# Gate and up matrices of each expert loaded as one 4 MB chunk instead of two of 2 MB

**Profile.** One profiled execution on the slowest core, in us unless ns is written; L12 is line 12 of the kernel. 1 busy time (PEld: TensorE's weight loads), 2 busy tenths in 40 slices (PEclk: granted clock), 3 DMA queues, 4 the chain that ended last, 5 costly groups with the idle time before them and its releaser, 6 DMA issues.

```text
span 1206.0 us, 15419 instructions
## 1 busy us (share of the span) xinstructions
PE 1107.6 (92%) x6470; PEld 519.9 (43%) x6470; DVE 268.1 (22%) x571; ACT 150.1 (12%) x326; POOL 27.4 (2%) x40
## 2 busy tenths in 40 slices
PE   8999999999999988888888888888888888888997
PEld 6887787543333333333333333333333333333336
DVE  1854235531111111111111111111111111111136
ACT  2012230210101000000000001000000000000033
POOL 2000000100000000000000000000000000000022
PEclk8999999999999999999999999999999999999999
DMA  9853535469999999999999999999999999999960
GB/s 301 301 173 105 210 121 198 174 260 425 424 432 427 428 430 429 428 427 431 427 428 430 429 428 427 432 427 428 430 429 428 427 432 427 428 429 428 426 283 35
DMA packets 52669, 439.60 MB, mean 364 GB/s; under 512 B 5003, under 2 KB 23971, under 8 KB 27556
## 3 DMA queue, kind: packets, MB, share of 16 engines
q1 hardware_dynamic: 52356, 438.19, 87.4%
q10 hardware_dynamic: 288, 1.05, 0.2%
HBM read 438.17 MB, written 1.05 MB: 364 GB/s over the span
## 4 chain that ended last, share of the span: by engine, by line
DMA 52%; PE 44%; DVE 2%; issue 1%; ACT 1%; SPq 0%; POOL 0%; POOLq 0%; DVEq 0%
DMA ring_low<-in_w_up 51%; PE bank L321 16%; PE bank L651 11%; PE bank L342 5%; PE bank L749 2%; PE bank L769 2%; PE bank L288 1%; PE bank L352 1%; PE bank L679 1%; PE bank L680 1%; PE bank L916 1%; DMA reg_c<-in_conv_w 1%; PE bank L795 0%; PE bank L329 0%; ACT wide L410 0%
## 5 line engine op out<-in xcount | busy, mean ns | idle before, releaser
L321 PE MATMUL bank<-ring_low,wide 128*64 128x512 f32 x2016 | 455.3, 596 | 57.4 <-DMA ring_low<-in_w_up 54.3
L321 PEld LDWEIGHTS bank<-ring_low,wide 128*64 128x64 f32 x2016 | 137.8, 136 | 355.9 <-issue 235.9
L342 PE MATMUL bank<-ring_high,wide 128*64 128x512 f32 x1024 | 226.8, 595 | 21.3 <-ACT wide L410 21.3
L342 PEld LDWEIGHTS bank<-ring_high,wide 128*64 128x64 f32 x1024 | 70.7, 137 | 155.9 <-issue 127.9
L387 DVE TENSOR_SCALAR wide<-bank 128x512 f32<-128x512 f32 x32 | 22.1, 692 | 460.5 <-PE bank L321 460.5
L651 PE MATMUL bank<-hnT,ring_low 128*128 128x256 f32 x512 | 115.3, 386 | 0.8 <-DVE hnT L1155 0.8
L651 PEld LDWEIGHTS bank<-hnT,ring_low 128*128 128x128 f32 x512 | 98.1, 193 | 16.0 <-issue 1.3
L391 DVE TENSOR_SCALAR wide<-bank 128x512 f32<-128x512 f32 x32 | 22.1, 692 | 225.3 <-PE bank L321 225.3
L288 PEld LDWEIGHTS bank<-sel,wide 128*128 128x128 bf16 x1536 | 54.1, 118 | 24.8 <-issue 24.3
L352 PE MATMUL bank<-wide 64*128 64x512 f32 x256 | 63.9, 616 | 0.0
L288 PE MATMUL bank<-sel,wide 128*128 128x64 bf16 x1536 | 57.4, 199 | 0.0
(11 more groups left out here) (215 smaller groups left out, 567.4 us busy)
## 6 DMA issues: line engine op xcount, KB each, us to landing
ring_high<-in_w_down SPq DMA_DIRECT2D x64, 2048.0 KB, 21.8
ring_low<-in_w_up SPq DMA_DIRECT2D x64, 2048.0 KB, 25.6
ring_low<-in_w_gate SPq DMA_DIRECT2D x62, 2048.0 KB, 24.4
ring_low<-in_w_in SPq DMA_DIRECT2D x18, 1024.0 KB, 8.8
wide<-in_w_o SPq DMA_DIRECT2D x2, 2048.0 KB, 13.0
ring_low<-in_w_ple_gate SPq DMA_DIRECT2D x4, 1024.0 KB, 17.2
ring_low<-in_w_attn_out SPq DMA_DIRECT2D x1, 2048.0 KB, 7.5
ring_low<-in_w_conv_out SPq DMA_DIRECT2D x1, 2048.0 KB, 9.1
```

What stands on the lines that cost most here:

```text
L321: last = nc.tensor.matmul(dst[n * 64:(n + 1) * 64, :], xT[:, GROUP * c + kk, :], at[:, col + n * HALF:col + (n + 1) * HALF], start=False, ...
L342: last = nc.tensor.matmul(bank_y[n * 64:(n + 1) * 64, :], hT[:, k % 4, (k // 4) * 64:(k // 4 + 1) * 64], ring_slot(slot)[:, kk * D + n * H ...
```

**Timings so far.**

| | before |
|---|---|
| median of 3 runs | 1208.47 us (1207.62 to 1209.38) |
| profiled execution, its own time | 1208.55 us |
| span of the profile | 1206.0 us |
| TensorE busy | 1107.6 us (92%) |
| matmuls of gate and up (L321) | 455.3 us busy, 57.4 us idle before them, 54.3 of it for DMA |
| matmuls of down (L342) | 226.8 us busy, 21.3 us idle before them |
| DMA over the span | 439.60 MB, 364 GB/s |
| share of the chain that ended last | DMA 52%, TensorE 44% |

**Computes.**

```python
N_EXPERTS, TOP_K, D_MODEL, EXPERT_FF = 32, 4, 1024, 1024
# h = h + MoE(rmsnorm(h)): top-4 of 32 experts, clamped SwiGLU, softmax over selected router logits
g = min(x @ w_gate[e] + b_gate[e], 7.0)
u = clip(x @ w_up[e] + b_up[e], -7.0, 7.0)
y = (g * sigmoid(1.702 * g) * (u + 1)) @ w_down[e] + b_down[e]
h = h + sum over the 4 chosen experts of weight * y
```

**Patch.** Gate and up become one chunk each: 4 MB, eight neighbouring rows (32 KB) per partition. Down keeps its two chunks of 2 MB. The ring has four slots in place of six, in the same SBUF. TensorE waits once for a whole gate or up matrix and releases it once. The features of the tokens are turned in groups of eight, which span both halves of a row of the residual, so the turns wait for both. The gate matrix ahead is still four tiles for each of the last two experts; they come from the new order of rows. The first expert's loads are reordered to fit the SBUF of the new slots, and the loads of the final gate matrix wait for the last expert's whole gate.

```diff
-    GROUP = 4
-    RING = 3 * 8 // GROUP
+    GROUP = 8
+    DOWN_GROUP = 4
+    RING = 4
...
         def ring_slot(c):
-            half = GROUP // 2
-            reg, first = (ring_low, c * half) if c * half < FRONT else (ring_high, c * half - FRONT)
-            return reg[:, first:first + half, :].rearrange("p s n -> p (s n)")
+            if c < 2:
+                return ring_low[:, 4 * c:4 * c + 4, :].rearrange("p s n -> p (s n)")
+            return ring_high[:, 2 * c - 4:2 * c - 2, :].rearrange("p s n -> p (s n)")
+
+        def chunk_rows(e, c):
+
+            if c < 2:
+                return (w_gate, w_up)[c][0, e].rearrange("(p k) n -> p (k n)", p=P)
+            return w_down[0, e, (c - 2) * HALF:(c - 1) * HALF, :].rearrange("(p k) n -> p (k n)", p=P)
...
-        def load_chunks(sp, i, e, first_chunk=0):
-            for c in range(first_chunk, RING):
+        def load_chunks(sp, i, e, kept=0):
+            for c in range(RING):
                 if not isinstance(i, int) or i > 0:
                     sp.wait_ge(s["chunk_used"], (i - 1) * RING + (c + 1))
-                rows = mats[c // PER_MAT][0, e, (c % PER_MAT) * ROWS:(c % PER_MAT + 1) * ROWS, :]
-                sp.dma_start(ring_slot(c), rows.rearrange("(p k) n -> p (k n)", p=P)).then_inc(chunk_dma[c], 16)
+                skip = 0 if c else kept * D
+                sp.dma_start(ring_slot(c)[:, skip:], chunk_rows(e, c)[:, skip:]).then_inc(chunk_dma[c], 16)
...
-            for c in range(PER_MAT):
-                slot = which * PER_MAT + c
-                if GROUP * c in place:
-                    pe.wait_ge(kept_dma, 16 * sum(len(pieces) for pieces in kept_gate.values()))
-                else:
-                    pe.wait_ge(chunk_dma[slot], (i + 1 - missed(before, slot)) * 16)
-                for kk in range(GROUP):
-                    at, col = place.get(GROUP * c + kk, (ring_slot(slot), kk * D))
-                    for n in range(2):
-                        last = nc.tensor.matmul(dst[n * 64:(n + 1) * 64, :], xT[:, GROUP * c + kk, :],
-                                                at[:, col + n * HALF:col + (n + 1) * HALF],
-                                                start=False, stop=c == PER_MAT - 1 and kk == GROUP - 1)
-                last.then_inc(s["chunk_used"], 1)
+            if place:
+                pe.wait_ge(kept_dma, 16 * sum(len(pieces) for pieces in kept_gate.values()))
+            pe.wait_ge(chunk_dma[which], (i + 1) * 16)
+            for k in range(KD):
+                at, col = place.get(k, (ring_slot(which), k * D))
+                for n in range(2):
+                    last = nc.tensor.matmul(dst[n * 64:(n + 1) * 64, :], xT[:, k, :],
+                                            at[:, col + n * HALF:col + (n + 1) * HALF],
+                                            start=False, stop=k == KD - 1)
+            last.then_inc(s["chunk_used"], 1)
...
-            for c in (4, 5):
-                load_first(c)
-            sp.wait_ge(s["block_done"], NB)
-            for c in (3, 0):
+            for c in (2, 3):
                 load_first(c)
             sp.wait_ge(s["silu_ready"], 1)
...
-            for c in [1, 2]:
-                if c == AO_SLOT // 2:
-                    sp.wait_ge(s["branch_a"], 1)
-                    sp.dma_start(p_sb, p[0, 0].rearrange("(t p) d -> p t d", p=P)).then_inc(p_dma, 16)
-                if c == CO_SLOT // 2:
-                    sp.wait_ge(s["branch_c"], 4)
-                    sp.dma_start(b_down_sb, b_down[0]).then_inc(bdown_dma, 16)
-                load_first(c)
+            sp.wait_ge(s["block_done"], NB)
+            sp.wait_ge(s["branch_a"], 1)
+            sp.dma_start(p_sb, p[0, 0].rearrange("(t p) d -> p t d", p=P)).then_inc(p_dma, 16)
+            load_first(0)
+            sp.wait_ge(s["branch_c"], 4)
+            sp.dma_start(b_down_sb, b_down[0]).then_inc(bdown_dma, 16)
+            load_first(1)
...
-                turn_rows(0, half, "h_mid", half + 1)
+                turn_rows(0, half, "h_mid", 2)
...
-            turn_rows(1, 0, "h_mid", 3)
+            turn_rows(1, 0, "h_mid", 4)
```

More of the change, by code:

```diff
@@ L48, in build_block @@
     BLK = 256
-    GROUP = 4
-    RING = 3 * 8 // GROUP
+    GROUP = 8
+    DOWN_GROUP = 4
+    RING = 4
     FRONT = 8
-    PER_MAT = RING // 3
     PLE_GROUP = 2
@@ L154, in build_block @@
         attn_sb = view(reg_c, 0, 1024, "p (k t) -> p k t", k=KA)
-        gains_in = [reg_c[0:KD // GROUP, 512:512 + GROUP * P], reg_a[0:KD // PLE_GROUP, 0:PLE_GROUP * P]]
+        gains_in = [reg_a[0:KD // GROUP, 1024:1024 + GROUP * P], reg_a[0:KD // PLE_GROUP, 0:PLE_GROUP * P]]
         p_sb = view(reg_c, 0, 512, "p (t d) -> p t d", t=NT)
@@ L183, in build_block @@
                      E - 1: [(0, 4, reg_e[:, 0:4096])]}
-        kept_chunks = {e: sum(tiles for _, tiles, _ in pieces) // GROUP for e, pieces in kept_gate.items()}
-        def missed(i, c):
-            return sum(e < i and c < n for e, n in kept_chunks.items())
+        kept_tiles = {e: sum(tiles for _, tiles, _ in pieces) for e, pieces in kept_gate.items()}
         ident = sb("ident", [P, P], F32)
@@ L268, in build_block @@
         w_in_k = w_in[0].rearrange("(k p) n -> p k n", p=P)
-        mats = [w_gate, w_up, w_down]
-        ROWS = D // PER_MAT
-        def load_chunks(sp, i, e, first_chunk=0):
-            for c in range(first_chunk, RING):
+        def load_chunks(sp, i, e, kept=0):
+            for c in range(RING):
                 if not isinstance(i, int) or i > 0:
                     sp.wait_ge(s["chunk_used"], (i - 1) * RING + (c + 1))
-                rows = mats[c // PER_MAT][0, e, (c % PER_MAT) * ROWS:(c % PER_MAT + 1) * ROWS, :]
-                sp.dma_start(ring_slot(c), rows.rearrange("(p k) n -> p (k n)", p=P)).then_inc(chunk_dma[c], 16)
+                skip = 0 if c else kept * D
+                sp.dma_start(ring_slot(c)[:, skip:], chunk_rows(e, c)[:, skip:]).then_inc(chunk_dma[c], 16)
         def pe_gather(pe, i, b):
@@ L300, in pe_gather_gates, with pe_expand @@
             last.then_inc(s["gathered"], 1)
-        def pe_expand(pe, i, b, which, kept=(), before=0):
+        def pe_expand(pe, i, b, which, kept=()):
             dst = bank_u if which else bank_g
@@ L328, in pe_turn @@
             for j in range(4):
-                last = nc.tensor.transpose(bank_u[:, j * P:(j + 1) * P], h_act[:, features(j)], ident[:])
+                last = nc.tensor.transpose(bank_u[:, j * P:(j + 1) * P], h_act[:, features(j, DOWN_GROUP)], ident[:])
             last.then_inc(s["turned"], 1)
@@ L335, in pe_down @@
             pe.wait_ge(s["gslot_ready"], prepared)
-            for c in range(PER_MAT):
-                slot = 2 * PER_MAT + c
+            for c in range(2):
+                slot = 2 + c
                 pe.wait_ge(chunk_dma[slot], (i + 1) * 16)
-                for kk in range(GROUP):
-                    k = GROUP * c + kk
+                for kk in range(DOWN_GROUP):
+                    k = DOWN_GROUP * c + kk
                     for n in range(2):
@@ L370, in dve_select @@
                 dve.wait_ge(s["gathered"], i - (back - 1))
-                dve.wait_ge(s["chunk_used"], (i - back) * RING + 2 * PER_MAT)
+                dve.wait_ge(s["chunk_used"], (i - back) * RING + 2)
             nc.vector.tensor_scalar(hot[:, b, :], expert_hot[:, bass.ds(e, 1)].broadcast_to([3 * E, SLOTS]), 1.0, None,
@@ L385, in dve_activate @@
         def dve_activate(dve, i):
-            dve.wait_ge(s["chunk_used"], i * RING + PER_MAT)
+            dve.wait_ge(s["chunk_used"], i * RING + 1)
             nc.vector.tensor_scalar(g_clip, bank_g[:, :], SWIGLU_LIMIT, None, ALU.min).then_inc(s["gclip_ready"], 1)
@@ L389, in dve_activate @@
             nc.vector.tensor_tensor(g_clip, g_clip, g_sig, ALU.mult).then_inc(s["gglu"], 1)
-            dve.wait_ge(s["chunk_used"], i * RING + 2 * PER_MAT)
+            dve.wait_ge(s["chunk_used"], i * RING + 2)
             nc.vector.tensor_scalar(u_clip, bank_u[:, :], SWIGLU_LIMIT, -SWIGLU_LIMIT, ALU.min,
@@ L479, in load_first @@
             def load_first(c):
-                rows = mats[c // PER_MAT][0, 0, (c % PER_MAT) * ROWS:(c % PER_MAT + 1) * ROWS, :]
-                sp.dma_start(ring_slot(c), rows.rearrange("(p k) n -> p (k n)", p=P)).then_inc(chunk_dma[c], 16)
+                sp.dma_start(ring_slot(c), chunk_rows(0, c)).then_inc(chunk_dma[c], 16)
             for n in range(FRONT, FRONT + 4):
@@ L519, in _ @@
                     sp.wait_ge(s[done], count)
-                    c, r = divmod(first_tile, GROUP)
-                    rows = w_gate[0, e, c * ROWS:(c + 1) * ROWS, :].rearrange("(p k) n -> p k n", p=P)
-                    sp.dma_start(place.rearrange("p (k n) -> p k n", n=D), rows[:, r:r + tiles, :]
+                    sp.dma_start(place, chunk_rows(e, 0)[:, first_tile * D:(first_tile + tiles) * D]
                                  ).then_inc(kept_dma, 16)
@@ L526, in _ @@
             for i in kept_gate:
```

(14 more changed lines are left out.)

**Effect.** Change in run time: +0.73%.

The change makes the kernel slower: 1216.66 us, the median of six runs (1215.48 to 1222.12), against 1208.49 us for the kernel before on the same chip (1207.62 to 1211.14). The ratio is 1.0073, with a 95% interval of 1.0053 to 1.0094. The profiled execution took 1216.76 us with a span of 1214.2 us, 8.2 us more than the span before.

The account below looks back on a forecast made before the run. The prediction took weight transfers as the bound where the change acts. Costs of 3.0, 3.4 and 0.3 us made +6.7; less 3.5 us for larger packets, net +3.2 us, giving 1211.7 us, range 1206.5 to 1216.0.

Parts of the forecast that it names:

- slower as the likeliest side: Whole kernel: slower by over 0.2% had chance 0.57, within 0.2% 0.31, faster by over 0.2% 0.12.
- The late start of the transfers: First expert's gate: the continuous stream waits for all of it, 254.55 instead of 251.31 us; 3.0 us with the ramp's loss.
- The products left behind the last landing: After the last bound up matrix lands, TensorE has 7.1 us of products left instead of 3.65; 3.4 us more.
- The estimate for the front: In the front, waiting for both halves of the residual adds 0.3 us.
- The saving by larger packets: Gate and up transfers: 32 KB packets save between perhaps nothing and near 5.8 us over 29 experts; taken as 3.5 us.
- 13 ns per packet: Weight transfers: estimated fixed cost per packet, from 403 GB/s at 4 and 8 KB against 428 at 16 KB.
- two terms: On the path that sets the end: the stream's late start, 3.0 us, and products after the last up landing, 3.4 us.
- coarser chunks would not starve the queue in the steady part: Steady expert loop: 22 us from up's release to its next landing, 10 us of transfer, so 12 us of slack.

**Why the prediction was right in direction and too small.**

The prediction gave 1211.7 us with a range up to 1216.0, and slower as the likeliest side. Measured were 1216.66 us, 8.2 us more than before, just outside the range. The stated mechanisms were there with nearly their sizes; one was missing from the sum, and it costs 5.9 us in the profiles.

**The main cause of the outcome.** The kernel became slower by two costs of about equal size, and larger packets gave back half of one. The coarse chunks cost 6.3 us: in a kernel with 4 MB chunks, but packets of 16 KB and the old gather, the stretch from the first expert's gate products to the last wait for up grew by 2.87 us, and the stretch from there to the last down products by 3.43. The larger packets give back 3.4 us. The gather of tokens, whose weight loads now step over eight bf16 elements instead of four, costs 4.9 us behind the first gate products and 1.0 us ahead of them. With this step alone put into the kernel before, all chunks still 2 MB, it took 1216.21 us beside 1209.13. With the step alone taken out of the kernel after, it took 1212.79 in place of 1216.66. So the times put the gather at 7.1 and 3.9 us, each uncertain by 2.6 us or more.

**The late start of the transfers was right.** The prediction said that the stream starts only when the whole first gate has been read, for 3.0 us. The first request moved from 251.31 to 255.05, and the run with 4 MB chunks, 16 KB packets and the old gather puts its worth at the last wait at 2.87 us.

**The products left behind the last landing were right.** It counted 7.1 instead of 3.65 us, so 3.4 more, and the same run measured 3.43. The kernel after with only up split into halves showed that this is no matter of up alone: TensorE then waited for the whole gate in place of up (33.8 us in all), and the time was 1218.25 us, no gain.

**The estimate for the front was about right.** It was 0.3 us for waiting for both halves of the residual. In the two kernels with 4 MB chunks and the old gather, the stretch from the first 128 matmuls of the input projection to the first gate products grew by 0.4 and 0.65 us.

**The saving by larger packets came out at its size, in part by luck.** The prediction left open whether packets or completions set it and took 3.5 us, a value between nothing and the 5.8 that its own 13 ns per packet gave; no row decided for it. With 4 MB chunks in 16 KB packets the cycle of an expert is 29.36 us, with 32 KB packets 29.21. From the first gate products to the last wait that is 853.04 against 849.62 us: 3.42 saved by the packets, none by there being fewer chunks. The Trainium skill, DMA: Bandwidth & Descriptors, section "Why small descriptors are slow (HBM only)", tells of a fixed overhead per packet in the DMA engine. This case agrees that a cost per packet exists: an engine moves 16 packets fewer per expert and saves 0.15 us, about 9 ns for each. The 13 ns came from 226 to 239 us, a window that was rough for this: a third of its bytes already went in 16 KB packets.

**The step that failed: the sum took it that two terms, with 0.3 us in the front, are all that lies on the path.** It treated the gather as unchanged, since its line is not in the diff. But the column slice it uses takes its step from `GROUP`. A gather went from 1.79 us to 3.08. Two of them lie between the last wait for up and the end, which is 2.63 us (65.60 against 62.97 us from there to the last down products). The first one lies ahead of the first gate products and went from 2.08 to 3.06 us. In the middle of the kernel the others hide: the waits for transfers fell from 54.3 to 33.7 us.

**The second part of that miss: the transfers did stand still once.** The prediction held that coarser chunks would not starve the queue in the steady part. There they do not. But before it, while TensorE sets the pace, the slower gather put off the release of expert 1's gate, so that its successor was asked for 32.55 us after the one before, where it was 29.61 in the kernel before. 1.3 us of it is the gather, 1.7 us a lower clock: from 275 to 290 us TensorE was busy without a gap, the granted clock was 0.89, and 32 gate matmuls took 8.16 us in place of 7.04, with smaller losses in what stood before them. Over the stretch up to the last wait the kernel after lies 2.29 us behind the one with the old step (851.91 against 849.62). The same fall of the clock stands in the profile of the kernel before with the wider step (8.73 us for 7.04), but not in that of the kernel with up in halves, which has the wider step too, and in none of the four profiles with a narrower gather. So whether the gather brings it is open; of the 4.9 us, the 2.6 behind the last wait are sure, and of the other 2.3 a part belongs to the clock.

The sum as it came, in the profiles: 1.74 in the front, 1.0 of it the gather; 2.87 late start; 3.42 back for the packets; 2.29 for the standstill; 3.43 and 2.63 behind the last wait; 0.1 at the end. That is 9.6 us. The profile before had a lower clock in the input projection (30.25 us in place of 27.89 for its first 128 matmuls) and started it 0.92 us earlier, which takes back 1.44: 8.2 us. Without the gather's 5.9 us the first sum is 3.7, beside the prediction's 3.2. That the medians also lie 8.2 us apart does not confirm each term: the executions of one kernel lie 3.5 us apart and more (the ten with 4 MB chunks, 16 KB packets and the old gather 7.5), and each profile shows one of them.

**What to carry to other kernels.**

When a constant that sets a layout is changed, follow it to every line that reads it: here the order of the rows in the transfers decides the step at which TensorE reads its weights, in a line that the diff leaves alone. Price a coarser chunk at both ends of a stretch bound by transfers: the first release comes later, and more products stand behind the last landing; what larger packets save in between is small and grows with the length of the stretch. And where two coarse chunks follow each other, splitting one of them moved the wait to the other here. Before a difference of a few us between two profiles is explained, compare a stretch that the change does not touch: here the clock at the start alone differed by 2.4 us.

**What was not expected of the hardware.**

TensorE's weight load of 128 bf16 columns depends on their distance: 97 ns when they touch, 118 at a step of 4 elements, 158 at 7 and 173 at 8. The whole gather of 48 loads and matmuls takes 1.79 us at 4 and 3.08 at 8. The Trainium skill, Advanced Engine Details and Errata, section "SBUF Cachelines", says that SBUF has lines of 16 bytes and that at least two hits on a line are needed to hide the access time. The slow end agrees: at eight elements each one lies on a line of its own, and the load is slowest. But at a step of four, with two elements on a line, it already takes 21 ns more than at one, and the even climb from there does not look like a limit reached at once. The Trainium skill, SBUF — State Buffer, section "Door 1: The DMA port swizzle", calls a step of up to 8 bf16 free. Here the load at 8 takes 76 ns more than the 97 of neighbouring elements, and the measurement decides.

Matmuls can also be slower behind a longer wait. In the two kernels with 4 MB chunks and the old gather TensorE idled 2.3 to 2.5 us for up 30 times, and after 23 of them the next 32 matmuls took 8.6 to 8.8 us in place of 7.09; in a window of such a stretch the granted clock was 0.50. After waits of 1.0 to 1.3 us in the same two profiles they took 7.09, and so they did after those of 1.37 and 1.39 us in the kernel after. The two falls of the clock at expert 1's gate products had no wait over 0.7 us in the 12 us before them, so an earlier wait is not the only thing that can bring one. Most of these falls hide behind the transfers. But one that comes at the last expert is on the path: in the profile with the old step put back alone it cost 1.69 us. So a faster gather, which lengthens the wait, can lose a part of its gain again.
